# Neighbourhood attention on one Trainium2 core: GpSimd turns each bias table into the order of the scores, and the next scores wait for the maximum pass alone

### Which function is being tuned?

```python
s = concat([q @ k_local.T + rpb_bias,      # masked outside the 8 x 16 window
            q @ k_ctx.T])                  # no bias on the context keys
p = softmax(s)
y = (p @ concat([v_local, v_ctx])) * gate
```

### Which lines change?

- The tables are loaded into staging buffers (`bias_raw`) in their old order. GpSimd copies each from there into its slot in the order in which the scores lie (`set_bias`), and writes the zeros of the context columns. VectorE then reads table and scores contiguously; its zero memsets are gone.
- The first table of a layer is staged by ScalarE's queue and set before GpSimd splits the last two weight slabs ahead of the attention; the other eight are staged one after the other in `raw`, each after GpSimd has set the one before. GpSimd masks `raw` itself once both weight slabs are split.
- A slot is rewritten only after the maxima of the tiles that read it. The order of tiles becomes 1, 2, 3, 4, 0, 5, 7, 6.
- TensorE's next scores wait for `s_read`, which the pass increments, and not for the negation (`nm_ready`).

```diff
-NA_ORDER = [1, 2, 0, 3, 4, 7, 5, 6]
+NA_ORDER = [1, 2, 3, 4, 0, 5, 7, 6]
...
-        biasA = at("biasA", W_CT, [P, 2, SEQ])
-        biasB0 = at("biasB0", W_B + 2 * NEAR_KEYS, [P, SEQ])
+        biasA = at("biasA", W_CT, [P, 3, NEAR_KEYS])
+        biasB0 = at("biasB0", W_B + 2 * NEAR_KEYS, [P, NEAR_KEYS])
+        bias_raw0 = at("bias_raw0", W_B, [P, SEQ])
...
-        bias_slot = [[biasA[:, 0, :], biasA[:, 1, :]], [biasB0[:], raw[0][:]]]
+        bias_slot = [[biasA[:, 0, :], biasA[:, 1, :]], [biasA[:, 2, :], biasB0[:]]]
+        bias_raw = [[PT0[:], bias_raw0[:]], [raw[0][:], raw[1][:]]]
...
-        CUTS = (0, 14, LAYER_AT[1] + 14, G_RMIX)
+        CUTS = (0, 14, G_CONV, G_CONV + 2, LAYER_AT[1] + 14, LAYER_AT[1] + G_CONV, LAYER_AT[1] + G_CONV + 2, G_RMIX)
...
+        bias_order = [(j, t) for j in range(PAIRS) for t in (1, 0, QT - 1)]
...
             def biases(l):
-                units, ub = na_units(l), na_base(l)
-                for j in range(PAIRS):
-                    if j == 0:
-                        sp.wait_ge(bias_clear, 2 * l + 2)
+                for n, (j, t) in enumerate(bias_order[1:]):
+                    if n == 0:
+                        sp.wait_ge(stage_clear, l + 1)
                     else:
-                        sp.wait_ge(nm_ready, 2 * (ub + j * na_tiles(l)))
-                    load_bias(sp, l, j, 0)
-                    sp.wait_ge(nm_ready, 2 * (ub + units.index((j, 0)) + 1))
-                    load_bias(sp, l, j, QT - 1)
-                    sp.wait_ge(nm_ready, 2 * (ub + units.index((j, QT - 1)) + 1))
-                    if j + 1 < PAIRS:
-                        load_bias(sp, l, j + 1, 1)
+                        sp.wait_ge(bias_set, 9 * l + n + 1)
+                    load_bias(sp, l, j, t, 1, stage_in)
+                sp.wait_ge(bias_set, 9 * (l + 1))
...
+            def set_bias(l, n):
+
+                j, t = bias_order[n]
+                units, ub = na_units(l), na_base(l)
+                if n:
+                    pool.wait_ge(stage_in, 128 * (8 * l + n))
+                else:
+                    pool.wait_ge(stage_first, 128 * (l + 1))
+                if t == QT - 1:
+                    pool.wait_ge(nm_ready, 2 * (ub + units.index((j, 0)) + 1))
+                elif j and t:
+                    pool.wait_ge(nm_ready, 2 * (ub + units.index((j - 1, QT - 1)) + 1))
+                elif j:
+                    pool.wait_ge(nm_ready, 2 * (ub + j * na_tiles(l)))
+                slot = bias_slot_of(j, t)
+                c0 = ROW if t == QT - 1 else 0
+                k0, z0 = (CTX, 0) if t == QT - 1 else (0, NEAR_KEYS - CTX)
+                for a in range(2):
+                    b = bias_slot[slot][a]
+                    G.memset(b[:, z0:z0 + CTX], 0.0)
+                    last = G.tensor_copy(b[:, k0:k0 + NEAR_KEYS - CTX].rearrange("p (c r) -> p c r", r=ROWS),
+                                         bias_raw[1 if n else 0][a].rearrange("p (r c) -> p c r", c=GRID_W)[:, c0:c0 + ROW_LOC, :])
+                last.then_inc(bias_set, 1)
+
             for g0, turns, places in runs(CUTS):
+                for l in range(2):
+                    if g0 == LAYER_AT[l] + G_CONV:
+                        set_bias(l, 0)
+                    if g0 == LAYER_AT[l] + G_CONV + 2:
+                        pool.wait_ge(split_done, g0)
+                        G.memset(raw[0][:], MASKED)
+                        G.memset(raw[1][:], MASKED).then_inc(stage_clear, 1)
+                        for n in range(1, 9):
+                            set_bias(l, n)
...
-                        pe.wait_ge(nm_ready, 2 * (ub + i))
+                        pe.wait_ge(s_read, 2 * (ub + i))
...
-                V.memset(biasA[:], MASKED).then_inc(bias_clear, 1)
-                V.memset(biasB0[:], MASKED)
-                dve.wait_ge(split_done, g0 + G_CONV + 1)
-                V.memset(raw[0][:], MASKED).then_inc(bias_clear, 1)
+                V.memset(PT0[:], MASKED)
+                V.memset(bias_raw0[:], MASKED).then_inc(bias_clear, 1)
...
                     if t in (0, 1, QT - 1):
-                        dve.wait_ge(bias_in[bias_slot_of(j, t)], bias_count(l, j, t))
-                        V.memset(zeros(j, t, 0), 0.0)
-                        own.link(V.memset(zeros(j, t, 1), 0.0))
+                        dve.wait_ge(bias_set, 9 * l + bias_order.index((j, t)) + 1)
...
-                        if t < QT:
-                            c0 = ROW_LOC if t == QT - 1 else 0
-                            b = bias_slot[bias_slot_of(j, t)][a].rearrange("p (r c) -> p c r", c=GRID_W)[:, c0:c0 + ROW, :]
-                        else:
-                            b = zeros(j, 1, a)
-                        p, s = [x.rearrange("p (c r) -> p c r", r=ROWS) for x in (probabilities(i, a)[:, :size],
-                                                                                  ps[:, o:o + size])]
-                        own.link(V.tensor_tensor_reduce(out=p, in0=s, in1=b, scale=1.0, scalar=MASKED, op0=ALU.add,
-                                                        op1=ALU.max, accum_out=m[:, a:a + 1]))
+                        b = bias_slot[bias_slot_of(j, t if t < QT else 1)][a]
+                        b = b if t < QT else b[:, NEAR_KEYS - CTX:]
+                        p, s = probabilities(i, a)[:, :size], ps[:, o:o + size]
+                        V.tensor_tensor_reduce(out=p, in0=s, in1=b, scale=1.0, scalar=MASKED, op0=ALU.add,
+                                               op1=ALU.max, accum_out=m[:, a:a + 1]).then_inc(s_read, 1)
+                        dve.wait_ge(s_read, 2 * (ub + i) + a + 1)
                         V.tensor_scalar(m[:, 2 + a:3 + a], m[:, a:a + 1], -1.0, None, ALU.mult).then_inc(nm_ready, 1)
```

More of the change, by code:

```diff
@@ L304, in build_kernel @@
                                                             sem("hn_var"), sem("hn_std"), sem("hn_done"))
-        bias_in = [sem("bias_in0"), sem("bias_in1")]
-        s_ready, nm_ready = sem("s_ready"), sem("nm_ready")
+        stage_first, stage_in, stage_clear, bias_set = sem("stage_first"), sem("stage_in"), sem("stage_clear"), sem("bias_set")
+        s_ready, s_read, nm_ready = sem("s_ready"), sem("s_read"), sem("nm_ready")
         p_ready, pt_ready, pt_dve, pt_act = sem("p_ready"), sem("pt_ready"), sem("pt_dve"), sem("pt_act")
@@ L369, in groups_before, with load_bias @@
             return sum(len(range(first, turned_groups(t), step)) for _, t in done)
-        def bias_tile(t):
-            return t if t in (0, QT - 1) else 1
         def bias_slot_of(j, t):
             return (j + (t in (0, QT - 1))) % 2
[L379 to L391, removed]
+        bias_order = [(j, t) for j in range(PAIRS) for t in (1, 0, QT - 1)]
+        def load_bias(eng, l, j, t, place, landed):
             for x, nx in BIAS_ROWS:
@@ L397, in load_bias @@
                     src = bias[b:b + nx, :, a, :].rearrange("x (y q) n -> (x y) q n", y=2)
-                    eng.dma_start(bias_slot[slot][a][r:r + 2 * BLK_W * nx, k0:k0 + LOC],
-                                  src[:, BLK_W * t:BLK_W * (t + 1), :]).then_inc(bias_in[slot], 16)
+                    eng.dma_start(bias_raw[place][a][r:r + 2 * BLK_W * nx, k0:k0 + LOC],
+                                  src[:, BLK_W * t:BLK_W * (t + 1), :]).then_inc(landed, 16)
         def probabilities(i, a):
@@ L515, in _ @@
                         split(x % 2, k, g)
-                if g0 + 2 * turns in CUTS[1:3]:
-                    weighted_queries(CUTS.index(g0 + 2 * turns) - 1)
+                for l in range(2):
+                    if g0 + 2 * turns == LAYER_AT[l] + 14:
+                        weighted_queries(l)
         FULL = [(0, 0, 512), (512, 512, 512), (1024, 1024, 256)]
@@ L1313, in _ @@
                     evac_values(6 * l + 3 + c, 3)
-                act.wait_ge(bias_clear, 2 * l + 1)
-                load_bias(act, l, 0, 1)
+                act.wait_ge(bias_clear, l + 1)
+                load_bias(act, l, 0, 1, 0, stage_first)
                 for c in range(3):
@@ L1805, in _ @@
                 own.leave(PAIRS)
-                V.memset(biasA[:], MASKED).then_inc(bias_clear, 1)
-                V.memset(biasB0[:], MASKED)
-                dve.wait_ge(split_done, g0 + G_CONV + 1)
-                V.memset(raw[0][:], MASKED).then_inc(bias_clear, 1)
+                V.memset(PT0[:], MASKED)
+                V.memset(bias_raw0[:], MASKED).then_inc(bias_clear, 1)
                 units, ub = na_units(l), na_base(l)
-                def zeros(j, t, a):
-                    return bias_slot[bias_slot_of(j, t)][a].rearrange("p (r c) -> p r c", c=GRID_W)[:, :, ROW_LOC:ROW]
                 def maxima(i):
```

### Where does the old version spend its time?

How to read it: one execution, slowest core, us unless ns; L and a number is a source line. 1 busy time by engine, 2 the same in 40 slices (tenths; PEclk the granted TensorE clock), 3 DMA queues, 4 the chain that set the end, 5 groups by cost and what they waited for, 6 DMA issues and landing times.

```text
span 3226.7 us, 41362 instructions
## 1 busy us (share of the span) xinstructions
PE 3120.1 (97%) x17382; PEld 2527.6 (78%) x17382; DVE 1511.6 (47%) x1647; ACT 730.4 (23%) x940; POOL 1131.6 (35%) x525
## 2 busy tenths in 40 slices
PE   6999998899999999899999999999899999999998
PEld 5877886787878787788577788788688888888877
DVE  3124508428733423824677601443664056155477
ACT  2011215312231122511245501122211001001132
POOL 2222230026643222034133444453244344443442
PEclk9999999999999999999999999999999999999999
DMA  6200011333231011112111111112211111111211
GB/s 238 78 27 14 33 43 44 112 117 134 66 128 40 10 45 40 60 40 98 72 46 46 40 53 50 39 53 98 78 52 46 52 46 48 50 46 52 106 44 72
DMA packets 60188, 206.07 MB, mean 64 GB/s; under 512 B 5904, under 2 KB 7696, under 8 KB 60048
## 3 DMA queue, kind: packets, MB, share of 16 engines
q1 hardware_dynamic: 42384, 143.15, 13.7%
q10 hardware_dynamic: 17664, 60.87, 5.0%
HBM read 187.22 MB, written 16.78 MB: 63 GB/s over the span
## 4 chain that ended last, share of the span: by engine, by line
PE 77%; DVE 10%; issue 7%; POOL 3%; DMA 2%; ACT 1%; ACTq 0%; POOLq 0%; DVEq 0%; SPq 0%
PE ps L561 66%; DVE Sb L1839 3%; PE ps L846 2%; POOL w_hi L480 1%; POOL w_lo L482 1%; DVE C L2070 1%; DMA raw<-s 1%; PE ps L1034 1%; DMA modfirst<-modw 1%; PE ps L756 1%; PE ps L671 1%; PE ps L536 1%; PE ps L589 1%; PE ps L1015 0%; PE ps L762 0%
## 5 line engine op out<-in xcount | busy, mean ns | idle before, releaser
L480 POOL TENSOR_TENSOR w_hi<-raw,pool_zero 128x1024 fp32r<-128x1024 f32 (+2 forms) x242 | 457.6, 1891 | 2000.8 <-PE ps L561 1826.9
L482 POOL TENSOR_TENSOR w_lo<-raw,w_hi 128x1024 fp32r<-128x1024 f32 (+2 forms) x242 | 639.1, 2641 | 19.0
L561 PE MATMUL ps<-h_hi,w_hi 128*128 128x512 f32 (+1 forms) x1808 | 481.9, 363 | 6.2 <-POOL w_lo L482 2.5
L561 PE MATMUL ps<-g_hi,w_hi 128*128 128x512 f32 x1488 | 465.9, 394 | 2.1 <-DVE g_lo L2151 1.5
L561 PE MATMUL ps<-h_hi,w_lo 128*128 128x512 f32 (+1 forms) x1808 | 461.9, 352 | 0.0
L561 PE MATMUL ps<-h_lo,w_hi 128*128 128x512 f32 (+1 forms) x1808 | 461.5, 351 | 0.0
L561 PE MATMUL ps<-g_lo,w_hi 128*128 128x512 f32 x1488 | 459.1, 390 | 0.0
L561 PE MATMUL ps<-g_hi,w_lo 128*128 128x512 f32 x1488 | 459.1, 390 | 0.0
L561 PEld LDWEIGHTS ps<-h_hi,w_hi 128*128 128x128 f32 x1808 | 296.4, 188 | 76.5 <-issue 24.3
L561 PEld LDWEIGHTS ps<-h_hi,w_lo 128*128 128x128 f32 x1808 | 293.7, 188 | 48.9
L561 PEld LDWEIGHTS ps<-g_hi,w_hi 128*128 128x128 f32 x1488 | 279.4, 189 | 67.2 <-issue 7.0
(11 more groups left out here) (333 smaller groups left out, 3529.6 us busy)
## 6 DMA issues: line engine op xcount, KB each, us to landing
raw<-s SPq DMA_DIRECT2D x226, 512.0 KB, 3.5
modring<-modw ACTq DMA_DIRECT2D x32, 512.0 KB, 4.6
x_saved<-Y ACTq DMA_DIRECT2D x2, 4096.0 KB, 12.8
modfirst<-modw SPq DMA_DIRECT2D x4, 1024.0 KB, 10.7
modfirst<-modw ACTq DMA_DIRECT2D x4, 1024.0 KB, 19.4
xin<-x_saved ACTq DMA_DIRECT2D x1, 4096.0 KB, 13.4
B<-x_saved ACTq DMA_DIRECT2D x1, 4096.0 KB, 15.5
x_saved<-B ACTq DMA_DIRECT2D x1, 4096.0 KB, 11.7
```

The lines of the kernel that those rows point to most:

```text
L480: G.tensor_tensor(w_hi[s][:, :n], raw[s][:, :n], zero.to_broadcast([P, n]), ALU.add).then_inc(hi_done, 1)
L482: G.tensor_tensor(w_lo[s][:, :n], raw[s][:, :n], w_hi[s][:, :n].bitcast(F32), ALU.subtract)\
L561: last = T.matmul(ps[:, o + c0:o + c0 + size], wt[s][:, kk], xx[:, k, t0:t0 + size], start=(x == 0 and n == 0), stop=(x == k_n - 1 and n = ...
```

### What were the times without the change?

| | us |
|---|---|
| median of 3 runs | 3225.45 (3223.82 to 3229.87) |
| the profiled execution, its own time | 3228.54 |
| its span in the trace | 3226.7 |
| TensorE busy | 3120.1 (97%) |
| VectorE busy | 1511.6 (47%) |
| ScalarE busy | 730.4 (23%) |
| GpSimd busy | 1131.6 (35%) |
| granted TensorE clock, mean | 0.995 of full speed |
| share of VectorE's score pass (L1839) in the chain that ended last | 3% |
| share of the score matmuls (L846) in it | 2% |

### What did the forecast say?

TensorE was to become the limit of the attention tiles, at about 3.9 us a tile. Tiles -19, zeros and waits beside them -4, late tables +4 summed to -19 us: 3206 us, range 3198 to 3216.

### Faster or slower?

About level: a run takes 0.14% less time than it did.

| | before | after |
|---|---|---|
| median of 20 runs each, us | 3226.68 | 3221.31 |
| ratio, 95% interval | | 0.9986 (0.9979 to 0.9992) |
| span of the profiled execution, us | 3226.7 | 3219.3 |
| VectorE busy, us | 1511.6 | 1465.6 |
| GpSimd busy, us | 1131.6 | 1172.7 |

The change makes the kernel 0.14% faster, some 5 us, where 19 us were forecast. The time lies above the forecast range (3198 to 3216 us), and 0.14% (interval 0.08 to 0.21%) lies where the prediction had put a chance of 0.05 (within 0.2%).

The account below looks back on a forecast made before the run.

Parts of the forecast that it names:

- What bounds the stage: Neighbourhood-attention stages: VectorE's passes alternate with TensorE's scores, 4.31 us a tile; with the short pass TensorE becomes the limit.
- The pass: VectorE's score pass of 640 in a tile: 0.85 us when contiguous instead of 1.27, so 0.84 us less a tile.
- The gain of a tile: 48 tiles of 640 keys: VectorE's part 1.04 us shorter, TensorE's floor about 3.9 us, some 0.4 kept: 19 us.
- Zeros and other waits: Zero memsets, 2 x 0.27 us at each of 18 tables, leave VectorE; perhaps 4 us with waits beside them.
- The moved wait: TensorE's next scores no longer wait for VectorE's negation: 0.2 us more off a tile, within the 1.04.
- The supply: GpSimd's turning takes 3.3 us a table; the last tile's, due behind tile 0 with two tiles' time, fits; late tables 4 us.
- the prediction's own two suspects: A layer's first edge table and the next pair's first table in layer 1 are due just when they arrive: 4 us.
- The other side: GpSimd's turned copy takes three times that, 18 tables each 2 to 3 us late: 3247 us; chance of slower 0.05.

### Why was the prediction wrong?

**The main cause.** Reading the tables contiguously brings some 19 us. The change pays for it with a serial supply of tables through one pair of staging buffers, and that takes 14 to 15 us back. With the contiguous read put alone into the kernel before (with wrong bias words, and no copies on GpSimd) the time fell from 3226.32 to 3207.30 us. With three quarters of the staging transfers left out, and everything else as in the changed kernel, it was 3206.95 us against 3221.31 for the change and 3226.68 before. Each table is loaded (eight DMA issues, 9.5 to 10 us from the first to the last landing), turned by GpSimd (2.1 us), and only then may the next load start, as there is one pair of staging buffers: 11.7 to 12 us a table. Layer 1 uses three tables in eight tiles, 8 x 4.07 = 32.6 us, and the supply needs 35 to 36.

**What bounds the stage.** The prediction said that VectorE's passes alternate with TensorE's scores, 4.31 us a tile, and that TensorE becomes the limit once the pass is short. Right: the scores of an undisturbed tile wait for nothing in the changed kernel.

**The pass.** The prediction estimated 0.85 us for the contiguous pass of 640 scores; it took 0.82 instead of 1.27. The two contiguous forms give (824 - 419) / (640 - 256) = 1.05 ns an element and 149 ns beside it; if the turned form has the same 149 ns, it took (1270 - 149) / 640 = 1.75 ns an element. The Trainium skill, "Vector Engine (DVE) Microarchitecture Reference", section "Measured stream behaviour on trn2", has 1.054 ns for contiguous streams and 1.73 ns when one source hops 4 KiB at every element; this trace agrees (1.05 and 1.75 ns), for a source that hopped 64 words at every element. The same section says that hops between runs of two or more adjacent words, starting on an 8-byte boundary, are free, and this trace agrees too: the pass of 256 for the context queries read its bias in runs of 16 words before and in one run after, 420 and 419 ns.

**The gain of a tile.** The prediction took 1.04 us off VectorE's part of a tile and let 0.4 us of it count, by taking TensorE's floor as 3.9 us: too large. The floor is 4.07 us and 0.25 us is kept, 12 us over 48 tiles and not 19. The pipelined end of the last matmuls should not have been taken off: in the changed kernel an undisturbed tile runs from 489.46 to 493.53 us with no wait of TensorE in it, 4.07 us, which is the 4.06 us of work read from the kernel before.

**Zeros and other waits.** Forecast 4 us for VectorE's zeros and the waits beside them; too small, by about as much as the tiles' 19 us were too large. With the tables supplied fast, the two stages took 11.2 and 9.9 us less than before, together 21 us, of which 12 are the tiles' 0.25 us; the other 9 are the zeros and late loads in the tiles with new tables and the shorter tiles at the start of layers and pairs. Both terms together were forecast as 23 us; that the sum comes near 21 is luck, as the two errors cancel. And it is not the move of the zeros to GpSimd that brings most of the 9 us: with the contiguous read alone, VectorE still writing the zeros, the two stages took 9.3 and 8.6 us less. The short pass gives VectorE slack, in which its zeros no longer cost.

**The moved wait.** That the next scores wait for the maximum pass alone, and not for its negation, was counted as 0.2 us of VectorE's 1.04. Put alone into the kernel before it gave 3223.39 against 3226.32 us (3 to 6 us by median and trace), and nothing measurable beside the short pass: with the negation waited for again the changed kernel took 3222.32 us (ratio to before 0.9987, against 0.9986). Both parts run into the same 4.07 us.

**The supply: the step that failed.** The prediction priced GpSimd's turning at 3.3 us a table, said that tile 7's table, due two tiles behind tile 0, fits, and took 4 us for two kinds of late tables. The price was too high (2.1 us measured), in part because it counted copies of 640 words, where the code copies 384 a head: by the same rate that is 2.4 us. What failed is the timing. It counted from the moment when the slot is free. But a load waits for the turning of the table before it, and takes 9.5 to 10 us itself. So tile 7's table of the first pair came late in both layers (TensorE stood 3.3 and 2.7 us), so did the next pair's first table in layer 1 (3.9 us) and the last pair's first (1.3 us). Compared with the kernel with three quarters of the staging transfers left out, the late tables cost 6.1 us in layer 0 and 9.4 in layer 1, where 4 us were forecast. Of the prediction's own two suspects, the first edge table of a layer cost nothing (in layer 0 VectorE waited 0.65 us for it, and the tile's interval stayed at 4.06 us); the next pair's first table in layer 1 did come late. The kernel before loaded straight into the slots, and VectorE waited for a load hardly at all (0.8 us in layer 0, 1.2 in layer 1).

The chain also starts late: its first load begins 5.4 us (layer 0) and 5.3 us (layer 1) after the layer's first scores, behind the split of the last weight slab and the masking of the staging buffers. In layer 1 the sixth table of the chain was ready 76.5 us after the first scores, 5.3 of late start and 71.2 of six cycles, and by an estimate from the intervals without late tables it was due at about 66. No run moved the start alone, so how the loss divides between the late start and the cycle stays open; with the shorter cycle (load 4.8 us) the same late start cost nothing.

**The clock behind a late table.** Of those 15.5 us some 4.3 are not the wait but what follows: one interval of 6.80 us instead of 4.07 in layer 0 and one of 5.59 in layer 1. TensorE's granted clock of the changed kernel in stretches of 1 us (PE busy, PEld, DVE, ACT, POOL, PEclk, DMA share, GB/s):

```profile
506.00:507.00 1.00, 0.00 (x0) 0.00 (x0) 0.00 (x0) 0.00 (x0) 1.00 (x3) 1.00 0.00 0
...
508.00:509.00 1.00, 0.00 (x0) 0.00 (x0) 0.97 (x5) 0.70 (x1) 0.00 (x0) 0.61 0.10 18
509.00:510.00 1.00, 0.94 (x4) 0.65 (x6) 0.96 (x5) 1.00 (x5) 0.00 (x0) 0.50 0.32 110
...
515.00:516.00 1.00, 1.00 (x18) 0.83 (x16) 0.04 (x1) 0.00 (x0) 0.00 (x0) 0.97 0.18 69
```

In layer 0 the clock fell while TensorE stood idle for 3.3 us; it was at 0.50, the lower of its two levels (1.2 GHz), when work resumed, and stayed there for 6 us of work. The prediction had no such term. The Trainium skill, "TensorE: Matmul & The Clock Gate", part "The HAM clock gate", says that idleness halves TensorE's clock and activity gives it back; this trace agrees, with 1.00, 0.50 and back.

**The other side.** A turned copy three times as slow, and 3247 us, did not come. The late tables were real, but their cause was the chain of loads, not GpSimd's rate.

### What carries over to other kernels?

- When a buffer between two engines gets a staging step, price the whole cycle of one item (issues, landing, turning, release) against the time in which the consumer uses one, not the new work alone. Here 2.1 us of new work made a cycle of 12 us, against 32.6 / 3 = 10.9 us of use.
- When two fixes aim at the same wait, take the next engine's limit first: it caps their sum. The trace of the engine that becomes the limit gives that floor with its gaps, and nothing should be taken off it.
- A stall of TensorE can be followed by a stretch at half clock. Here a stall of 3.3 us cost 6.1 us in all, while one of 2.7 us cost no more than itself.

### What did the runs show of the hardware?

- Whether the clock falls behind a short stall varied: after 3.3 us idle it was at 0.50 when work resumed, after 3.9 us in layer 1 it fell just as work resumed (1.00 at 1292 to 1293 us, 0.65 in the next, then 0.50), after 2.7 us in layer 1 it did not fall (the next interval was 4.00 us). In the changed kernel with the negation waited for again it fell some 1.5 us after work had resumed behind 3.0 us of idleness:

```profile
507.00:508.00 1.00, 1.00 (x14) 0.75 (x11) 0.74 (x4) 1.00 (x3) 0.00 (x0) 0.99 0.38 143
508.00:509.00 1.00, 1.00 (x6) 1.00 (x6) 0.91 (x3) 0.07 (x2) 0.00 (x0) 0.50 0.24 47
```

- DMA issues of 40 and 120 KB took SyncE's queue 0.61 to 0.76 us each when one table of layer 0 was loaded, 5.8 us for the eight of them, so more than half of the 9.5 us from the first issue to the last landing was issuing.
